# Row shuffles between partitions: 48 transfers of 16 neighbouring partitions, or 14 with a step between partitions

### What is the reference?

```python
def depthwise_causal_conv(hist, a, w, b):
    full = jnp.concatenate([hist, a], axis=1)
    out = lax.conv_general_dilated(full, w[:, None, :].astype(full.dtype), window_strides=(1,),
                                   padding='VALID', dimension_numbers=('NWC', 'WIO', 'NWC'),
                                   feature_group_count=W_B)
    return out + b, full[:, -CONV_STATE:]

def layer(x, conv_hist, w_in, a_ln_g, a_ln_b, a_ws, a_bias, b_conv_w, b_conv_b,
          b_ln_g, b_ln_b, w_out, post_ln_g, post_ln_b):
    h = jnp.einsum('bsd,de->bse', x, w_in)
    u, v, ga, bv, bg, gb = jnp.split(
        h, [W_A, 2 * W_A, 3 * W_A, 3 * W_A + W_B, 3 * W_A + 2 * W_B], axis=-1)
    u = jax.nn.gelu(u, approximate=False)
    v = layer_norm(jax.nn.gelu(v, approximate=False), a_ln_g, a_ln_b)
    y_a = u * spatial_gating(v, a_ws, a_bias) * jax.nn.silu(ga)
    a = bv * jax.nn.sigmoid(bg)
    c, new_hist = depthwise_causal_conv(conv_hist, a, b_conv_w, b_conv_b)
    y_b = jax.nn.silu(layer_norm(c, b_ln_g, b_ln_b)) * jax.nn.silu(gb)
    y = jnp.einsum('bse,ed->bsd', jnp.concatenate([y_a, y_b], axis=-1), w_out)
    return layer_norm(ALPHA * x + y, post_ln_g, post_ln_b), new_hist, v
```

### What was edited?

The channels of branch B are put on the partitions in another order, by permuting weights, taps and vectors on the host. The two parities of the conv's rows and their 16 channels now alternate. A shuffle is then eight transfers of 32 partitions into every fourth partition of `Sb`, and two transfers within `Sb` from all even partitions to all odd ones, shifted by one column; these two wait for the eight. An unshuffle is four transfers of 64 partitions each. The bytes that are moved stay the same but for a column or two. The conv's weight matrix is built in two vector instructions in place of one, once per layer, and the history copy of GpSimd waits for the first eight transfers alone.

```diff
@@ build_nc @@
-        SB.append(SB[-1] + 16 * 16)
+        SB.append(SB[-1] + 16)
...
+        s_sa = [sem(f"sa{h}") for h in range(2)]
@@ pe_conv @@
-                e.wait_ge(s_wst, un.layer + 1)
+                e.wait_ge(s_wst, 2 * (un.layer + 1))
@@ act_conv @@
-                e.wait_ge(s_un, 256 * n)
+                e.wait_ge(s_un, 64 * n)
@@ dve_wst @@
-            e.scalar_tensor_tensor(
-                out=Wst[:].rearrange("p g i (o c) -> p (g i o) c", c=16),
-                in0=wTt[:, l].unsqueeze(2).broadcast_to([128, 256, 16]), scalar=0.5,
-                in1=i16m[:].unsqueeze(1).broadcast_to([128, 256, 16]), op0=ALU.mult, op1=ALU.mult).then_inc(s_wst, 1)
+            for o in range(2):
+                e.scalar_tensor_tensor(
+                    out=Wst[:].rearrange("p g i (c o) -> p (g i) c o", o=2)[:, :, :, o],
+                    in0=wTt[:, l, o::2].unsqueeze(2).broadcast_to([128, 128, 16]), scalar=0.5,
+                    in1=i16m[:].unsqueeze(1).broadcast_to([128, 128, 16]),
+                    op0=ALU.mult, op1=ALU.mult).then_inc(s_wst, 1)
@@ dve_yb @@
-            e.wait_ge(s_un, 256 * (n + 1))
+            e.wait_ge(s_un, 64 * (n + 1))
@@ pool_hist @@
-                    e.wait_ge(s_sb[h], SB[n])
+                    e.wait_ge(s_sa[h], 64 * n)
@@ sp_shuffle @@
             for q in range(4):
-                for R in range(2):
-                    b0 = 16 * (4 * R + q)
-                    for o in range(2):
-                        src = a2T[b0:b0 + 16, o].rearrange("p m c -> p (m c)")
-                        for d in range(2):
-                            p0 = 64 * R + 32 * d + 16 * o
-                            dst = Sb[p0:p0 + 16, 4 * q:4 * q + 4, :].rearrange("p m c -> p (m c)")
-                            e.dma_start(out=dst[:, 0:1087], in_=src[:, d:d + 1087]).then_inc(s_sb[q // 2], 16)
+                for o in range(2):
+                    e.dma_start(out=Sb[2 * o::4, 4 * q:4 * q + 4, :].rearrange("p m c -> p (m c)"),
+                                in_=a2T[32 * q:32 * q + 32, o].rearrange("p m c -> p (m c)")).then_inc(s_sa[q // 2], 16)
+            for h in range(2):
+                e.wait_ge(s_sa[h], 64 * (n + 1))
+                e.dma_start(out=Sb[1::2, 8 * h:8 * h + 8, :].rearrange("p m c -> p (m c)")[:, 0:2175],
+                            in_=Sb[0::2, 8 * h:8 * h + 8, :].rearrange("p m c -> p (m c)")[:, 1:2176]).then_inc(s_sb[h], 16)
@@ sp_unshuffle @@
-                for j in range(4):
-                    for o in range(2):
-                        b0, p0 = 16 * (2 * j + rr), 32 * j + 16 * o
-                        e.dma_start(out=cU[b0:b0 + 16, 2 * o * T:2 * (o + 1) * T],
-                                    in_=cT[p0:p0 + 16, 2 * rr * T:2 * (rr + 1) * T]).then_inc(s_un, 16)
+                for o in range(2):
+                    e.dma_start(out=cU[rr::2, 2 * o * T:2 * (o + 1) * T],
+                                in_=cT[o::2, 2 * rr * T:2 * (rr + 1) * T]).then_inc(s_un, 16)
@@ constants and host-side orders (c_i16, c_par, perm, convw, cvecs), of which @@
-            "c_i16": (k[:, None] % 16 == np.arange(16)[None, :]).astype(np.float32),
-            "c_par": ((k[:, None] // 16 % 2 == k[None, :] // 16 % 2) / 512.0).astype(np.float32),
+            "c_i16": (k[:, None] // 4 % 16 == np.arange(16)[None, :]).astype(np.float32),
+            "c_par": ((k[:, None] % 2 == k[None, :] % 2) / 512.0).astype(np.float32),
-    perm = (128 * (P // 32) + 16 * (2 * (2 * (P // 16 % 2) + m // 2) + m % 2) + P % 16).reshape(512)
+    perm = (128 * (P // 32) + 32 * m + 16 * (P % 2) + P % 32 // 2).reshape(512)
```

More of the change, by code:

```diff
@@ L1215 @@
     taps = taps.reshape(DEPTH, 34, 4, 4, 2, 16)
-    taps = taps.reshape(DEPTH, 34, 4, 2, 4, 16)
     convw = np.stack([np.stack([taps[:, 1 + u - p:1 + u - p + 32:4][:, :8] for p in range(2)], axis=-1) for u in range(4)], axis=0)
-    convw = convw.transpose(4, 0, 6, 1, 5, 3, 2, 7).reshape(128, DEPTH, 256)
+    convw = convw.reshape((2, 2) + convw.shape[1:]).transpose(6, 7, 1, 0, 2, 5, 4, 3, 8).reshape(128, DEPTH, 256)
     cvecs = np.stack([f(v).reshape(DEPTH, 4, 4, 2, 16) for v in (b_conv_b, b_ln_g, b_ln_b)], axis=1)
-    cvecs = np.broadcast_to(cvecs.transpose(2, 5, 0, 1, 3, 4)[:, None], (4, 2, 16, DEPTH, 3, 4, 2)).reshape(128, DEPTH, 24)
+    cvecs = np.broadcast_to(cvecs.transpose(2, 5, 0, 1, 4, 3)[:, :, None], (4, 16, 2, DEPTH, 3, 2, 4)).reshape(128, DEPTH, 24)
     chvec = np.concatenate([f(a_ln_g).reshape(DEPTH, 4, 128).transpose(2, 0, 1), cvecs], axis=2)
```

### What did one profiled run look like?

The page is one execution under the profiler, slowest core; times in us unless marked ns, Lnnn a source line. Parts: engine busy times, 40 slices in busy tenths (PEclk is TensorE's granted clock), DMA queues, the critical chain, the costliest instruction groups (busy, mean ns, idle before and its releaser), DMA issues.

```text
span 2326.1 us, 53119 instructions; the slowest of 8 cores (2297.3 to 2326.1 us)
## 1 busy us (share of the span) xinstructions
PE 2043.9 (88%) x18472; PEld 984.1 (42%) x18472; DVE 1323.6 (57%) x2370; ACT 1078.5 (46%) x2279; POOL 823.5 (35%) x1272
## 2 busy tenths in 40 slices
PE   6698999996879999998968999989899998989963
PEld 2344444443434444443434444444444444444431
DVE  2366655565546665554754556656555565655654
ACT  2355444454445544553444454554445455444542
POOL 1243343344324434443423333432333333233332
PEclk9799999998989999999989999999999999999976
DMA  9945654546545455456766444434344443434332
GB/s 161 174 124 130 145 115 117 130 117 143 112 98 133 122 141 144 106 127 147 163 145 150 117 109 122 123 98 123 95 113 105 119 118 105 123 93 115 99 94 67
DMA packets 183528, 283.86 MB, mean 122 GB/s; under 512 B 107680, under 2 KB 110496, under 8 KB 179424
## 3 DMA queue, kind: packets, MB, share of 16 engines
q1 hardware_dynamic: 165808, 229.31, 37.0%
q0 software_dynamic: 17456, 51.16, 13.5%
HBM read 140.40 MB, written 85.54 MB: 97 GB/s over the span
## 4 chain that ended last, share of the span: by engine, by line
SPq 34%; PE 29%; DVE 14%; issue 9%; DMA 8%; ACT 4%; POOL 1%; DVEq 0%; ACTq 0%; POOLq 0%
SPq L1075 16%; SPq L1086 13%; PE pb L363 10%; PE pb L465 9%; PE pb L375 5%; DMA cU<-cT 4%; SPq L1060 4%; PE pb L400 4%; ACT cT L520 2%; DMA Sb<-a2T 2%; DVE cT L831 2%; DVE st6v L813 2%; DVE cT L833 2%; DVE yT L706 2%; DVE xres L713 1%
## 5 line engine op out<-in xcount | busy, mean ns | idle before, releaser
L465 PE MATMUL pb<-w_o,yT 128*128 128x512 bf16 (+1 forms) x2080 | 484.3, 393 | 114.7 <-DVE yT L706 112.7
L465 PEld LDWEIGHTS pb<-w_o,yT 128*128 128x128 bf16 (+1 forms) x2080 | 206.2, 101 | 381.4 <-issue 162.3
L727 DVE SCALAR_TENSOR_TENSOR xres<-xres,pb 128x512 f32<-128x512 f32 (+1 forms) x260 | 175.8, 686 | 311.4 <-PE pb L465 311.3
L926 POOL TENSOR_TENSOR psc<-pst 128x2 f32<-128x2 f32 (+1 forms) x130 | 61.6, 474 | 764.2 <-ACT nt_a L531 764.2
L531 ACT ACTIVATE nt_a<-xres 128x512 bf16<-128x512 f32 (+1 forms) x260 | 164.3, 632 | 313.5 <-DVE xres L727 313.4
L553 ACT ACTIVATE sgb<-pb 128x512 f32<-128x512 f32 x128 | 76.5, 597 | 428.3 <-DVE yT L706 304.7
L961 POOL TENSOR_TENSOR tT<-tT,tmpa 128x512 f32<-128x512 f32 x128 | 167.3, 1335 | 273.8 <-ACT tmpa L617 273.8
L363 PE MATMUL pb<-xT,w_bg 128*128 128x512 bf16 (+1 forms) x1088 | 232.6, 373 | 25.3 <-DMA w_bg<-wb 18.8
L757 DVE SCALAR_TENSOR_TENSOR a2T<-tmpa,pb 128x512 bf16<-128x512 f32 x128 | 88.1, 690 | 288.0 <-PE pb L363 288.0
L375 PE MATMUL pb<-w_v,xT 128*128 128x512 bf16 (+1 forms) x1040 | 242.5, 393 | 0.0
L363 PE MATMUL pb<-xT,w_bv 128*128 128x512 bf16 (+1 forms) x1088 | 233.3, 373 | 10.4 <-DVE csq L841 8.5
(11 more groups left out here) (102 smaller groups left out, 2584.7 us busy)
## 6 DMA issues: line engine op xcount, KB each, us to landing
Sb<-a2T SPq DMA_DIRECT2D x1088, 34.0 KB, 2.0
xres<-xp SPq DMA_DIRECT2D x64, 512.0 KB, 7.0
cU<-cT SPq DMA_DIRECT2D x512, 64.0 KB, 2.5
x1f<-xres SPq DMA_DIRECT2D x64, 512.0 KB, 3.9
xres<-x1f SPq DMA_DIRECT2D x64, 512.0 KB, 5.9
yp<-xres SPq DMA_DIRECT2D x64, 512.0 KB, 3.5
x1b<-xres POOLq DMA_DIRECT2D x64, 256.0 KB, 5.4
xT<-xpT POOLq DMA_DIRECT2D x15, 1024.0 KB, 10.2
```

What stands on the lines that cost most here:

```text
L465: ins = e.matmul(bank(key)[:un.pt, :], lhsT=yT[:, k, 128 * j:128 * j + un.pt], rhs=W["o0" if n2 == 0 else "o1"][:, k, :], start=(k == 0), ...
L727: e.scalar_tensor_tensor(out=xres[j][:PT, 512 * n2:512 * n2 + 512], in0=xres[j][:PT, 512 * n2:512 * n2 + 512], scalar=ALPHA, in1=bank(key) ...
```

### How long did it take before?

| | us |
|---|---|
| time, median of 3 runs | 2336.49 (2331.81 to 2382.62) |
| the profiled execution | 2327.83 |
| its span, slowest core | 2326.1 |
| spans of the 8 cores | 2297.3 to 2326.1 |
| PE (TensorE matmul) busy | 2043.9 (88%) |
| DVE (VectorE) busy | 1323.6 (57%) |
| ACT (ScalarE) busy | 1078.5 (46%) |
| POOL (GpSimd) busy | 823.5 (35%) |

### What happened to the run time?

Change in run time: -8.2%.

The changed kernel takes 2141.11 us (2138.68 to 2146.5, 4 runs) against 2334.36 us; the ratio is 0.9179, with a 95% interval of 0.9151 to 0.9207. It is faster by 8.2%, about 193 us, where 102 us had been forecast. In some executions of either kernel the cores of one die run at a lower granted clock and the time is longer; every ratio here leaves these out, while a time in microseconds is the median of all executions.

The account below looks back on a forecast made before the run. The prediction took TensorE to set the pace, with waits behind the SP queue's row moves to be won. Shuffle 77 us and unshuffle 25 us made 102 us: 2336 - 102 = about 2235 us, range 2190 to 2330.

Parts of the forecast that it names:

- TensorE sets the pace: Whole kernel: TensorE is busy 2043.9 of 2326.1 us, the engines' work keeps its size, so at most 282 us can be won.
- The shuffle: Conv input: with fewer issues the second half's wait vanishes and the first half's shrinks, winning 77 of 102 us.
- the pauses without a releaser: TensorE waits of 37.1 us at the conv input's line, no releaser shown, counted to the shuffled input's 65.2 us.
- The unshuffle: Waits for yT: last group falls from eight issues to two, 2.5 us for each of 19 waits, halved to 25 us.
- The way to a slower kernel: Row moves: issues of 1.2 us and landings of 4 us, growing with rows, give about 2450 us; chance of slower 0.10.

### Why was the prediction right in its direction and too small by half?

The main cause of the gain: the SP queue issues in order, and a row move costs it about 0.59 us whatever it carries. 48 moves per unit took about 30 us of a period of 65 us, and TensorE waited behind them in two places. The run that shows it: the changed kernel with its shuffle as 16 direct transfers had a ratio of 0.9146 to the kernel before; with 28 transfers of 512 bytes per unit put into the same queue it had 1.0129, a loss of about 230 us, with the real moves unchanged. Up to 68 of these can come from a wait for the small transfers that was added with them in layer 0; in layer 1, where that wait cost nothing, a unit went from 61.3 to 67.5 us, the same 67.5 as in the kernel before.

Point by point:

- **That TensorE sets the pace and at most 282 us of idle time could be won.** Half right. The idle time fell by 145 us to 137.1. But TensorE's busy time fell too, from 2043.9 to 2004.7 us for the same 18472 products, while the mean granted clock rose from 0.951 to 0.976. In one unit 32 products took 8.48 us right after a wait of 3.08 us and 7.07 us where no wait came first. The two levels of the clock are 1.2 and 2.4 GHz, and in that unit the granted clock was 0.50, the lower one, in the first 2 us after the wait. So a wait can cost more than its own length: 39 us less of busy time that the forecast didn't count. The Trainium skill, on the page "TensorE: Matmul & The Clock Gate", in "What's actually happening", gives the same two states, 1.2 GHz when idle and 2.4 GHz when busy; the trace agrees, with 0.50 of full speed granted after that wait and 1.00 from 3 us after it.
- **The shuffle: three quarters of 102 us of waits, 77 us.** The right mechanism, somewhat small. The wait for Sb fell from 65.2 to 3.9 us and the unexplained pauses of the conv from 37.1 to 15.2, together 83 us. With the shuffle alone put back to 32 transfers the kernel lost 96 us, the slower clock included. The forecast had today's second half complete after 11.4 and 9.4 more, 20.8 us; measured, 32 issues and a landing end 21.9 to 24.4 us after the first, and TensorE wants the second half at 21.7.
- **That the pauses without a releaser belong to the shuffle.** Not as waits for data: they lie in the middle of a run of 128 products whose input is complete, and those of over 1 us end 1.2 to 1.6 us after a 16 KB transfer of the instruction queue has ended, 54 of 54 in five traces. That points to TensorE waiting for its instructions, which no run tests. Still they go with the number of issues in the shuffle: 9 to 15 us with 10 to 16, 37 to 46 us with 32, also where 16 of the 32 carried 512 bytes. Why is open.
- **The unshuffle: 25 us.** This is the step that failed most, by 51 us. It took six issues off the last group only, 2.5 us for each of 19 waits, and then halved that because other work was said to rule the rest. With the unshuffle alone put back to 16 transfers the kernel lost 76 us, and TensorE waited 94.1 us for yT in place of 43.5. The first group's eight issues are still running when the second group's data is ready, so all twelve issues that went away lay ahead of the last landing: the last issue came 9.6 us after the last SiLU and now comes 1.2 us after. And a late move meets another one. In layer 0 GpSimd issues a 1 MB load 5 us after the last SiLU, and rows issued beside it landed 6 to 8 us after their issue in place of 1.8. From the last SiLU to the last landing it was about 15 us in most units of layer 0, and is 3.0 now.
- **How much of the 76 us is that collision** the runs leave open. With the load held back in the kernel before, the landings fell to 1.9 us and the waits for yT in the middle of layer 0 vanished, but the time only to a ratio of 0.9964: TensorE then came earlier to the shuffle and waited there, 107.8 us in place of 65.2 (24.8 of them once, at the change of layers). The load held back in the kernel with 10 shuffle and 16 unshuffle transfers was not tried.
- **The order of channels.** Not in the sum. With all 48 transfers put back but the new order kept, the ratio was 0.9917 (0.9894 to 0.994), so 19 us (14 to 25) come with the order or its steps. By which mechanism is not shown.
- **The way to a slower kernel: issues and landings that grow with the rows.** Neither did. Issues took 0.579 us at 68 KB and 0.493 at 272 KB against 0.589 at 34 KB, and landings 2.1 to 2.4 us. The Trainium skill, on the page "Perfetto Trace Analysis", in "What 'DMA-bound' means", lists the sequencer of the issuing engine as a bound of its own beside the DMA engines; the trace before agrees, with 34% of the chain in the queue's issues while the DMA engines were busy for 43% of the time in layer 1.

By the runs the sum is 96 us for the shuffle, 76 for the unshuffle and 19 for the order, 191 in all, where the forecast had 77, 25 and nothing. The forecast had the right queue and the right direction, and each of its sizes was too small.

### What carries over to other kernels?

Count a queue's issues as time on one in-order engine: the number of transfers times the duration of one in the trace (0.59 us here), from the moment when the first input is there, for all groups in a row and not for the last alone. Then lay the time at which the last one lands beside the time at which the consumer comes; a lateness of 1.4 us on average, 31 times, came to 43 us of waits here, before the slower clock after each wait. When one of two waits in a unit is removed, look at what stands behind it, as its gain may move to the next.

### What did the runs show that was not expected?

- A transfer of 512 bytes costs the queue as much as one of 34 KB: 0.592 and 0.589 us at the median.
- Small SBUF moves beside a 1 MB load from another queue land 6 to 8 us after their issue, against 1.8 to 1.9 without it.
- The 64 KB moves of the unshuffle landed after 2.0 us with every second partition on both sides and after 2.5 us with 16 neighbouring ones.
- TensorE's pauses without a releaser end 1.2 to 1.6 us after a 16 KB transfer of the instruction queue; in layer 1 of the kernel before there is one in every second unit, and in seven of these in a row each lies four products later in the unit than the one before it.
